# Separate token ranges for the projections that feed a short convolution and a trailing mean

## What was changed

The products that feed the three-tap convolution (`x_in` and `C`) and the one that feeds the means (`u`) are computed for ranges of their own. In layer 0 the first go from token 27 in 353 columns instead of from 0 in 362, the other from 15 in 357; in layer 1 from 60 in 342 and from 45 in 347 instead of from 30 in 352. Their evictions from PSUM and the first sums of the means follow. The products behind the mixers and all of branch C stay on `R_in` and `R_out`.

```diff
--- before.py
+++ after.py
@@ -150,6 +150,8 @@
     (Rng(0, 362, 3), Rng(30, 352, 3)),
     (Rng(30, 352, 3), Rng(62, 512, 2)),
 ]
+R_CONV3 = [Rng(27, 353, 3), Rng(60, 342, 3)]
+R_POOL = [Rng(15, 357, 3), Rng(45, 347, 3)]
 R_FINAL = Rng(62, 512, 2)
 
 def _par_base(l):
@@ -417,19 +419,20 @@
 
             for j in range(4):
                 u = [2 * j, 2 * j + 1]
+                RA = R_CONV3[l]
                 tA = [TF(0), TF(1)]
                 cv = [TF(2), TF(3)]
                 slot = load_main(wl[:, 0 * E + u[0] * 128: 0 * E + u[0] * 128 + 256], 16)
                 for i in range(2):
-                    g = mm_group(proj_steps(slot, i * 128, xn, r_xn), R_in)
-                    ACT(v3(tA[i][0], R_in), pv(g, R_in), AF.Copy, g.res, tA[i][1])
+                    g = mm_group(proj_steps(slot, i * 128, xn, r_xn), RA)
+                    ACT(v3(tA[i][0], RA), pv(g, RA), AF.Copy, g.res, tA[i][1])
                     bg(3)
                 slot = load_main(wl[:, 2 * E + u[0] * 128: 2 * E + u[0] * 128 + 256], 16)
                 for i in range(2):
-                    g = mm_group(proj_steps(slot, i * 128, xn, r_xn), R_in)
+                    g = mm_group(proj_steps(slot, i * 128, xn, r_xn), RA)
                     cx, r_cx = tA[i]
                     co, r_co = cv[i]
-                    TT(v3(cx, R_in), pv(g, R_in), v3(cx, R_in), ALU.mult, g.res + r_cx, r_cx)
+                    TT(v3(cx, RA), pv(g, RA), v3(cx, RA), ALU.mult, g.res + r_cx, r_cx)
                     wc = PB + u[i] * 3
                     TS(co[:, LO:TL], cx[:, LO:TL], pcol(wc + 2), None, ALU.mult, None, r_cx + [r_par], r_co)
                     for sh in (1, 2):
@@ -455,16 +458,17 @@
             for j in range(4):
                 u = [2 * j, 2 * j + 1]
                 wlen = 2 ** (j + 1)
+                RP = R_POOL[l]
                 U = [TF(0), TF(1)]
                 XY = [TF(2), TF(3)]
                 P = [TB(4, 0), TB(4, 1)]
                 slot = load_main(wl[:, 4 * E + u[0] * 128: 4 * E + u[0] * 128 + 256], 16)
                 for i in range(2):
-                    g = mm_group(proj_steps(slot, i * 128, xn, r_xn), R_in)
+                    g = mm_group(proj_steps(slot, i * 128, xn, r_xn), RP)
                     Ui, r_Ui = U[i]
-                    ACT(v3(Ui, R_in), pv(g, R_in), AF.Copy, g.res, r_Ui)
+                    ACT(v3(Ui, RP), pv(g, RP), AF.Copy, g.res, r_Ui)
                     src, r_src = Ui, r_Ui
-                    lo_valid = R_in.lo
+                    lo_valid = RP.lo
                     sh = 1
                     st = 0
                     while sh < wlen:
```

## The program it belongs to

```python
xn = rms_norm(h, norm_g)
proj = jnp.einsum("bsd,dc->bsc", xn, w_in)
a_in, a_b, a_c, a_z, b_in, b_z, c_val, c_gate, c_z, gates = jnp.split(proj, split_pts, axis=-1)
y_a = a_b * causal_dwconv(a_c * a_in, conv_a_w) * jax.nn.silu(a_z)        # 3 taps
pooled = causal_multiscale_pool(b_in.reshape(b, s, 4, 256))              # windows 2, 4, 8, 16
y_b = jnp.einsum("bsgi,gio->bsgo", pooled, pool_w).reshape(b, s, e) * pool_scale * jax.nn.silu(b_z)
v = causal_dwconv(c_val * jax.nn.sigmoid(c_gate), conv_c_w) + conv_c_b   # 31 taps
y_c = jax.nn.silu(layer_norm(v, ln_c_g, ln_c_b)) * jax.nn.silu(c_z)
# h = h + (sum_b sigmoid(gate_b) * (y_b @ w_branch_out[b])) @ w_o ; then the per-layer embedding
```

## Where the time went without the edit

| | |
|---|---|
| time, median of 3 runs | 2810.5 us (2733.41 to 2932.87) |
| profiled execution | 2733.91 us |
| its span, core 0 | 2732.3 us (all cores 2721.1 to 2732.3) |
| PE busy | 2620.0 us, 96% |
| DVE busy | 1336.4 us, 49% |
| ACT busy | 358.0 us, 13% |
| mean granted TensorE clock, core 0 | 0.981 |

### Profiler output for the unedited kernel

How to read it: one execution, slowest core, us unless ns; L and a number is a source line. 1 busy time by engine, 2 the same in 40 slices (tenths; PEclk the granted TensorE clock), 3 DMA queues, 4 the chain that set the end, 5 groups by cost and what they waited for, 6 DMA issues and landing times.

```text
span 2732.3 us, 33287 instructions; the slowest of 8 cores (2721.1 to 2732.3 us)
## 1 busy us (share of the span) xinstructions
PE 2620.0 (96%) x15074; PEld 1474.3 (54%) x15168; DVE 1336.4 (49%) x1107; ACT 358.0 (13%) x335; POOL 213.6 (8%) x206
## 2 busy tenths in 40 slices
PE   3999999999999999999979999999999999999994
PEld 1566666666666666666646655544554444444442
DVE  3476676555762531212255666756467434221135
ACT  1000001101101311011120000110111022101111
POOL 0000000001000000001100000000100000000110
PEclk7899999999999999999989999999999999999997
DMA  7465565455645565566555556555565556556654
GB/s 166 47 78 70 70 77 71 69 80 66 86 65 85 79 94 72 68 78 85 68 90 66 74 78 78 74 76 76 72 79 79 82 74 107 77 71 74 89 70 141
DMA packets 353198, 218.62 MB, mean 80 GB/s; under 512 B 4000, under 2 KB 346016, under 8 KB 353056
## 3 DMA queue, kind: packets, MB, share of 16 engines
q0 software_dynamic: 345760, 188.82, 53.7%
q1 hardware_dynamic: 7296, 27.67, 3.1%
HBM read 393.55 MB, written 11.72 MB: 148 GB/s over the span
## 4 chain that ended last, share of the span: by engine, by line
PE 92%; DVE 4%; DMA 3%; ACT 1%; issue 1%; SPq 0%; DVEq 0%; ACTq 0%; POOLq 0%
PE psa L134 92%; DVE xn L134 1%; DVE Tt L134 1%; DMA par_s<-par 1%; ACT Tt L134 1%; DMA ring<-w_in 1%; DMA icnt_s<-icnt 0%; DVE h L134 0%; DVE yb L134 0%; DMA outT<-Tt 0%; SPq L134 0%; DVEq L99 0%; ACT L134 0%; ACTq L131 0%; DVEq L131 0%
## 5 line engine op out<-in xcount | busy, mean ns | idle before, releaser
L134 PE MATMUL psa<-xn,ring 128*128 128x352 bf16 (+2 forms) x11459 | 1969.3, 332 | 36.0 <-DVE xn L134 24.2
L134 PEld LDWEIGHTS psa<-xn,ring 128*128 128x128 bf16 x11520 | 1119.3, 98 | 880.6 <-DVE xn L134 42.5
L134 DVE SCALAR_TENSOR_TENSOR h<-h,par_s 128x1056 f32<-128x1056 bf16 (+1 forms) x480 | 624.1, 1300 | 13.1
L134 DVE TENSOR_TENSOR Tt<-psa,Tt 128x1056 f32<-128x1056 f32 (+2 forms) x128 | 159.2, 1244 | 713.9 <-PE psa L134 713.9
L134 ACT ACTIVATE Tt<-psa 128x1056 f32<-128x1056 f32 (+2 forms) x224 | 233.5, 1042 | 1808.0 <-PE psa L134 1781.1
L134 PE MATMUL psa<-yb,ring 128*128 128x352 bf16 (+1 forms) x1902 | 342.3, 338 | 1.0
L134 POOL DMA_DIRECT2D ring<-w_in x120 | 137.4, 1145 | 1700.4 <-PE psa L134 1672.0
L134 PEld LDWEIGHTS psa<-yb,ring 128*128 128x128 bf16 x1920 | 186.5, 97 | 153.0
L134 PE MATMUL psa<-acc,ring 128*128 128x352 bf16 (+1 forms) x1269 | 226.0, 338 | 0.6
L134 PEld LDWEIGHTS psa<-acc,ring 128*128 128x128 bf16 x1280 | 124.2, 97 | 102.0 <-issue 0.3
L134 DVE TENSOR_TENSOR h<-psa,h 128x1056 f32<-128x1056 f32 (+1 forms) x32 | 39.7, 1241 | 183.9 <-PE psa L134 183.9
(11 more groups left out here) (33 smaller groups left out, 422.4 us busy)
## 6 DMA issues: line engine op xcount, KB each, us to landing
ring<-w_in POOLq DMA_DIRECT2D x120, 1024.0 KB, 10.2
ring<-w_branch_out POOLq DMA_DIRECT2D x24, 1024.0 KB, 9.2
ring<-w_o POOLq DMA_DIRECT2D x16, 1024.0 KB, 10.6
ring<-w_ple_gate POOLq DMA_DIRECT2D x16, 1024.0 KB, 10.7
h<-xT SPq DMA_DIRECT2D x4, 2172.0 KB, 22.5
outT<-Tt SPq DMA_DIRECT2D x16, 512.0 KB, 4.5
h<-xT SPq DMA_DIRECT2D x6, 543.0 KB, 4.9
h_keep<-h SPq DMA_DIRECT2D x6, 543.0 KB, 9.2
```

The costliest lines, as they stand in the source:

```text
L134: ins = getattr(eng, o.meth)(**o.kw)
```

## A guess before measuring

TensorE, busy for 96% of the span, was taken to bound the kernel; 18,432 columns at 0.41 to 0.47 ns (7.6 to 8.7 us, perhaps 6) off 2733 us gave 2726 us, range 2716 to 2765.

## On the chip

New time over old: 0.9972, so close to no change.

The changed kernel takes 2724.8 us (median of 11 runs, lowest 2722.4), against 2733.3 us before (median of 11, lowest 2729.8). The ratio is 0.9972, with a 95% interval of 0.9962 to 0.9981: 7.7 us less, somewhere between 5 and 10. In some executions the cores of one die are granted a lower clock and the time is longer; the ratios, and the single times given for two of the experiments, leave those out, and a trace taken in one is read from the cores of the other die.

What follows compares the result with a forecast made beforehand.

Steps and rivals of the forecast that it cites:

- a saving of 6 to 8.7 us: Shortened matmuls of both layers: 18,432 columns save 7.6 us at 0.41 ns, 8.7 at 0.47, perhaps 6 if counts are rounded.
- the columns come off the end one for one: TensorE, wherever the change acts: columns taken from matmuls shorten the kernel nearly one for one, 0.41 to 0.47 ns each.
- weight transfers stay out of the way: Pooling stages: weight transfers land in 10.2 us, well inside the 14.4 us in which a slot of 96 matmuls is used.
- the odd starts: 1,024 shortened matmuls reading from odd elements: at half rate 150 ns each, 154 us, about 2880 us; slower overall 0.15.
- the upper price of a column, 0.47 ns: Layer 0 pooling: 155.1 ns for a 362 against 150.4 for a 352 sets the slope's upper end; saving 8.7 us.
- the guess that counts are rounded up to blocks: Matmul column counts: perhaps rounded up to some small block, as the dear 362 hints; saving then perhaps 6 us.

## Review

### Why the prediction was right, and which of its terms were not

The forecast was 2726 us, within 2716 to 2765 and most likely with no change beyond 2%, from a saving of 6 to 8.7 us; measured were 2724.8 us and a ratio of 0.9972, 7.7 us less.

The cause: TensorE bounds the stages in question (its matmuls hold 91% of the chain that ended last), and 2,304 of them became 5 to 10 columns shorter, 18,432 columns in all, worth 7.6 us. Matmuls of 352 and 512 columns follow each other at 150.4 and 216.6 ns, 0.414 ns a column. The Trainium skill, on the page "TensorE: Matmul & The Clock Gate", section "Wait — 56ns, not 53.3ns?", gives N / 2.4 GHz and about 2.5 ns for a matmul of N columns at full clock; worked out from that, 149.2 and 215.8 ns are an estimate for these two widths. The trace has about 1 ns more and nearly the same slope. The pooling stages, where the means' inputs are computed, show the saving on every core almost without scatter: 0.68 us in layer 0, 0.39 in layer 1. The stages with branch A, where the convolution's inputs are computed, lost 2.8 us in layer 0, on cores without a wait for weights of over half a microsecond, and 3.1 in layer 1, like clock against like. With 0.07 us of a shorter wait behind the pooling of layer 0 that is 7.0 us, inside the interval of the ratio.

That the columns come off the end one for one was claimed from the chain, and is shown by the larger dose: with the convolution's inputs cut to 300 columns a matmul, 40,700 columns less than in the changed kernel in layer 0 and 32,300 in layer 1, the two stages with branch A lost 18.0 and 13.5 us. Less the 0.7 us of 512 odd starts that went with them in layer 0 (the next point), that is 0.43 and 0.42 ns a column, and no core waited over 0.7 us for weights. That weight transfers stay out of the way was right too: a transfer of 1 MB lands in 10 to 12 us and a slot of weights lasts 14.

Three steps were off. The first two have opposite signs and cancel in part, and that was luck.

First, the odd starts: reads of bf16 columns that begin at an odd element. They were named as the strongest way to slower, at half rate and 150 ns a matmul, 154 us in all, and left out of the sum as free. They are neither. With 9,600 matmuls moved to odd elements and nothing else changed in their size, the kernel took 12.7 us more, 1.3 ns each, at 352 and at 512 columns alike. The change has 1,024 such matmuls (two of three in the ranges from 27, 15 and 45), so it pays 1.35 us for them. That a read may begin there at all is what the Trainium skill says on its page "SBUF — State Buffer", section "Operand start alignment": a bf16 operand may start at any multiple of 2 bytes, with the remark that this is about legality and not speed. The runs here read from such starts and give the speed. So the 384 matmuls of 347 columns brought 1.0 ns each and not the 2.1 of five columns; moved to an even start and one column wider they were shorter, 148.4 ns against 149.2.

Second, the upper price of a column, 0.47 ns. It was drawn through one point, 362 columns at 155.1 ns. The straight line through 352 and 512 puts 362 at 154.5, and 358 columns at even starts lie on it (152.9). So 362 is 0.6 ns dearer than its columns, not the columns dearer; leaving that width brought 0.6 ns once for 1,152 matmuls, 0.7 us. Why 362 is dear was not tried and stays open; it also was so with the neighbouring products moved to odd starts, 155 ns.

Third, the guess that counts are rounded up to blocks, giving 6 us. With 348, 352, 358 and 512 columns at even starts all within 0.4 ns of one line, no run shows such a step.

Put together: 18,432 columns at 0.414 ns are 7.6 us, the dear 362 adds 0.7, the odd starts take 1.35: about 6.9 us, beside 7.0 read from the stages and 7.7 from the times. What lies between the last two is smaller than the interval, and start-up alone scatters by as much: in the first stage, the profiled run of before has a wait of 3.3 us for weights on core 0 that no core had after. With the change made for the convolution alone, 79% of the columns, the ratio was 0.999 with an interval that holds no change; its five shorter runs, 2722.0 to 2724.5 us, lie below all of the kernel before, and its stages confirm its share.

### What to carry to other kernels

When a matmul engine is on the chain for nine tenths of the span, columns that nobody reads are worth their price one for one, but the price is small: count them (18,432 here, for 0.28% of the time) before hoping for per cents. Choose the ranges so that their starts and steps stay even, even at a column more: one column costs 0.41 ns, an odd start 1.3. For effects of a fraction of a per cent read one stage, in all cores, from first matmul to first matmul: the pooling stage of layer 0 repeated to 0.02 us from core to core where whole runs scattered by several us.

### What was not expected of the hardware

A matmul whose bf16 columns begin at an odd element costs 1.3 ns more at both widths measured (150.4 to 151.7 ns at 352 columns, 216.6 to 217.9 at 512). A matmul of 362 columns at even starts costs 0.6 ns more than the line through 352 and 512 (155.1 against 154.5); the cause is open. And the first stage of layer 1 comes in two lengths, 378.1 and 379.8 us on most cores for the same instructions: TensorE ran in pieces as its input arrived, with a granted clock of 0.67 to 0.74 over 20 us, and on some cores the return to the higher of its two levels, 2.4 GHz, came later than on others (0.94 against 1.00 over the next 20 us).
